# One more pair of k tiles of the last projection in seven products, its row sums made later

### What is the reference?

```python
def hybrid_layer(x, ...):
    ...
    o_a = from_heads(stick_breaking_attention(sb_q, sb_k, sb_v))      # 8 heads
    ...
    o_b = from_heads(chunk_causal_softmax_attention(q_mla, k_mla, v_mla))
    mixed = jnp.concatenate([o_a * jax.nn.silu(sb_gate), o_b * jax.nn.silu(mla_gate)], axis=-1)
    y = mixed @ w_out
    return x + rms_norm(y, post_norm_w)
```

### Which lines change?

The third entry of `SEVEN`, that of the last projection, takes three pairs of k tiles (2, 4, 6) in place of two (3, 5). The four steps of `out_acts` on VectorE move from turns 391, 392, 393 and 397 to turns 401, 402, 403 and 405, and the ScalarE copy between them from turn 395 to turn 404. Their tiles are 1536 columns wide in place of 1024 and lie in another part of `aux`. The first unit in seven products is now 406 (it was 408); the next pairs begin at 410 and 414.

```diff
 SEVEN = [dict(c=C_V + 2, which="A", quads=(0, 2, 4, 6), kept=0), dict(c=C_Q, which="B", quads=(3, 5), kept=1),
-         dict(c=C_OUT2 + 1, which="A", quads=(3, 5), kept=2)]
+         dict(c=C_OUT2 + 1, which="A", quads=(2, 4, 6), kept=2)]
...
-OUT_ACTS_AT = [FIRST[C_OUT2] + at for at in (-3, -2, -1, 3)]
+OUT_ACTS_AT = [FIRST[C_OUT2] + at for at in (7, 8, 9, 11)]
...
-                if u == OUT_ACTS_AT[3] - 2:
+                if u == OUT_ACTS_AT[3] - 1:
                     act.wait_ge(S["out_acts"], 1)
                     chunk_done(act, C_OUT2 - 1)
-                    nc.scalar.activation(out_sums(flat_b(hi)), out_sums(aux[:, H8:2 * H8]), ACT.Copy)\
+                    nc.scalar.activation(out_sums(flat_b(hi)), out_sums(aux[:, 4 * H8:5 * H8]), ACT.Copy)\
                         .then_inc(S["out_acts_hi"], 1)
...
             def out_acts(step):
 
                 n = 128 * OUT_PAIRS
-                room = aux[:, 3 * H8:3 * H8 + 4 * n]
+                room = aux[:, 5 * H8:5 * H8 + 4 * n]
...
-                sums_of = out_sums(aux[:, H8:2 * H8])
+                sums_of = out_sums(aux[:, 4 * H8:5 * H8])
```

### What does the profiler show before the change?

The page is one execution under the profiler, slowest core; times in us unless marked ns, Lnnn a source line. Parts: engine busy times, 40 slices in busy tenths (PEclk is TensorE's granted clock), DMA queues, the critical chain, the costliest instruction groups (busy, mean ns, idle before and its releaser), DMA issues.

```text
span 1250.7 us, 16238 instructions
## 1 busy us (share of the span) xinstructions
PE 1240.3 (99%) x5879; PEld 1032.3 (83%) x5879; DVE 929.0 (74%) x1471; ACT 804.7 (64%) x1257; POOL 204.8 (16%) x149
## 2 busy tenths in 40 slices
PE   9999999999999999999999999999999999999998
PEld 7888888888888888888788888889988888888886
DVE  5497998477786677898877775767688788577586
ACT  5798798865657556565666674447755555666553
POOL 1399999910000000000000010000000000000000
PEclk9999999999999999999999999999999999999999
DMA  9899998944566655667455555566655556654663
GB/s 347 267 255 247 274 249 250 268 165 140 183 198 188 186 184 185 203 187 218 156 162 153 165 155 191 182 191 166 195 169 168 168 156 198 192 161 152 185 200 136
DMA packets 133566, 243.86 MB, mean 195 GB/s; under 512 B 12144, under 2 KB 22512, under 8 KB 133360
## 3 DMA queue, kind: packets, MB, share of 16 engines
q1 hardware_dynamic: 129600, 229.40, 58.8%
q0 software_dynamic: 3600, 13.11, 5.3%
q10 hardware_dynamic: 288, 0.32, 0.1%
HBM read 227.60 MB, written 2.10 MB: 184 GB/s over the span
## 4 chain that ended last, share of the span: by engine, by line
PE 93%; DVE 2%; DMA 2%; ACT 2%; SPq 0%; issue 0%; DVEq 0%; ACTq 0%
PE PS L2059 26%; PE PS L2061 26%; PE PS L2060 26%; PE PS L2101 2%; PE PS L2103 2%; PE PS L2102 2%; PE PS L1969 2%; DMA w_raw<-in_a_w_in 2%; PE PS L1988 2%; PE PS L2271 1%; DVE w_lo L1243 1%; ACT w_hi L717 1%; PE PS L2167 0%; PE PS L2169 0%; PE PS L2168 0%
## 5 line engine op out<-in xcount | busy, mean ns | idle before, releaser
L717 ACT ACTIVATE w_hi<-w_raw 128x1024 fp32r<-128x1024 f32 (+2 forms) x383 | 393.0, 1029 | 313.9 <-PE PS L2061 262.3
L1243 DVE TENSOR_TENSOR w_lo<-w_raw,w_hi 128x1024 fp32r<-128x1024 f32 (+2 forms) x339 | 400.1, 1183 | 208.6 <-ACT w_hi L717 207.7
L2059 PE MATMUL PS<-w_hi,actA_hi 128*128 128x512 f32 x720 | 282.7, 393 | 1.0 <-DVE actA_lo L1475 0.7
L2061 PE MATMUL PS<-w_hi,actA_lo 128*128 128x512 f32 x720 | 280.6, 390 | 0.0
L2060 PE MATMUL PS<-w_lo,actA_hi 128*128 128x512 f32 x720 | 280.3, 389 | 0.0
L2059 PE MATMUL PS<-w_hi,actB_hi 128*128 128x512 f32 (+1 forms) x618 | 244.2, 395 | 0.0
L2061 PE MATMUL PS<-w_hi,actB_lo 128*128 128x512 f32 (+1 forms) x618 | 238.8, 386 | 0.0
L2060 PE MATMUL PS<-w_lo,actB_hi 128*128 128x512 f32 (+1 forms) x618 | 238.1, 385 | 0.0
L2059 PEld LDWEIGHTS PS<-w_hi,actA_hi 128*128 128x128 f32 x720 | 135.1, 188 | 29.7 <-issue 1.2
L2061 PEld LDWEIGHTS PS<-w_hi,actA_lo 128*128 128x128 f32 x720 | 135.2, 188 | 28.9
L2060 PEld LDWEIGHTS PS<-w_lo,actA_hi 128*128 128x128 f32 x720 | 135.2, 188 | 27.3
(11 more groups left out here) (419 smaller groups left out, 1609.6 us busy)
## 6 DMA issues: line engine op xcount, KB each, us to landing
w_raw<-in_a_w_in SPq DMA_DIRECT2D x95, 512.0 KB, 5.7
w_raw<-in_w_in SPq DMA_DIRECT2D x88, 512.0 KB, 3.7
w_raw<-in_w_kv SPq DMA_DIRECT2D x64, 512.0 KB, 3.9
w_raw<-in_b_w_in SPq DMA_DIRECT2D x64, 512.0 KB, 3.8
w_raw<-in_a_w_out SPq DMA_DIRECT2D x32, 512.0 KB, 3.8
w_raw<-in_b_w_out SPq DMA_DIRECT2D x32, 512.0 KB, 3.7
w_raw<-in_w_out SPq DMA_DIRECT2D x32, 512.0 KB, 4.3
tap_products<-tap_products POOLq DMA_DIRECT2D x25, 512.0 KB, 8.1
```

The costliest lines, as they stand in the source:

```text
L717: nc.scalar.activation(split_slot(u)[0][:, f:2 * w], w_raw[:, RAW_SLOT[u], f:2 * w], ACT.Copy)\
L1243: V.tensor_tensor(wl, w_raw[:, RAW_SLOT[u], f:2 * w], wh.bitcast(F32), ALU.subtract)\
L2059: T.matmul(bank, ah, wh[:, kk, :], start=(first or opens_last and tok == 1) and kk == 0, stop=False)
L2061: ins = T.matmul(bank, al, wh[:, kk, :], start=False, stop=last and kk == 1)
```

### What were the times without the change?

| what | before |
|---|---|
| time, median of 3 runs | 1252.89 us (1252.0 to 1253.61) |
| the profiled execution's own time | 1252.73 us |
| its span | 1250.7 us |
| TensorE (PE) busy | 1240.3 us, 99% |
| VectorE (DVE) busy | 929.0 us, 74% |
| ScalarE (ACT) busy | 804.7 us, 64% |
| chain of work that ended last, by engine | PE 93%, DVE 2%, DMA 2%, ACT 2% |
| granted TensorE clock, 1190 to 1200 us | 1.00 |
| busy from 1190 to 1200 us | PE 10.00, DVE 7.42, ACT 5.65 us |

### What was expected?

The prediction took TensorE to bound the kernel, busy in all of the stretch. A 4.2 us wait at unit 406 less 1.3 us of gain made 2.9 us more, for 1256.0 us, range 1253.4 to 1258.2.

### Faster or slower?

Change in run time: +0.45%.

The kernel became slower: 1258.05 us (median of 5 runs, 1256.78 to 1258.64), against 1252.0 us (1251.78 to 1253.61, 5 runs) for the kernel before on the same chip. The ratio is 1.0045, with a 95% interval from 1.0034 to 1.0056.

What follows compares the result with a forecast made beforehand.

Steps and rivals of the forecast that it cites:

- The gain: Last projection: three matmuls fewer, 0.68 us, and no 0.7 us TensorE wait for the last heads' gating; together 1.3 us.
- The wait: TensorE at unit 406, due at 10.9 us, waits about 4.2 us, once, for row sums ending at about 15.0 us.
- The reason given: Turns 402 and 403: VectorE uses up 1.50 us idle; ScalarE copies weight sums first, row sums 10.7 to 12.1 us.
- perhaps a little clock lost after the wait: TensorE behind the wait at unit 406: a possible small clock loss, given no size beside the 2.9 us sum.
- The forecast sum: Whole kernel: wait of 4.2 us less gain of 1.3 us, 2.9 us more.
- The way to no loss: VectorE and ScalarE nearer back to back, wait at most 2 us, kernel 1253.6 us; chance of within 0.2%: 0.34.

### Why was the prediction right, and where a size was off?

The main cause of the loss is one wait of TensorE. The change makes the row sums of the last projection in the four turns before the first unit that needs them, and that unit comes two units earlier than before. TensorE then sits idle for 4.6 us at unit 406, because VectorE has more work listed ahead of the last of these sums than time, and its clock, which falls to 1.2 GHz meanwhile, costs about 2.2 us more. With the change otherwise whole and the row sums one turn earlier the wait was 0.75 us, the clock stayed full, and the kernel took 1251.02 us against 1251.65 us before (ratio 0.9996, from 0.9987 to 1.0006); with the change as it is the ratio is 1.0045 (1.0034 to 1.0056).

- The gain was forecast as 1.3 us: three matmuls fewer (0.68 us), and an end to the 0.7 us that TensorE waited for the gating of the last heads, because the last step of the row sums no longer stood before that gating on VectorE. Both are there. The count of matmuls fell by three, and the wait is gone from the trace. With the third pair alone, and the sums in their old turns, that wait was 1.2 us, because the step grew from 1.22 to 1.75 us, and the time did not move (1251.83 us, ratio 1.0001).
- The wait was forecast as about 4.2 us, with the last step of the row sums on VectorE from 13.3 to 15.0 us after TensorE began unit 402. In the trace TensorE began unit 402 at 1177.39 us and was due at unit 406 at 1188.28 us, 10.9 us later as forecast; the step ran from 1190.92 to 1192.67 us, which is 13.5 to 15.3 us. So it ended 4.4 us after unit 406 was due, and another 0.36 us, which the sum had left out, passed before the first matmul at 1193.03 us. (The profile counts 4.59 us of idle time, from the end of the matmul before.)
- The reason given had two parts. One was VectorE's own work: its turns before the wait would run full, with the idle time used up. The trace bears this out, and it is the larger part: from the split of turn 401 on VectorE had 15.9 us of work up to the end of the last step, and 12.25 us until unit 406 was due, 3.6 us too few. The other part was the order of the lists: ScalarE's copy of the row sums behind the copies of the weight sums, behind that copy the half split (of unit 407, only half of whose weights are split there), and the last step behind the half split. The trace shows these in that order, with ScalarE idle until 1185.80 us and for another 0.46 us later, while the third step lay there finished since 1184.6 us; but it cost VectorE no more than 0.75 us of idle time. The row sums one turn earlier, with the copy ahead of the weight sums and the last step ahead of the half split, cut the wait by 3.84 us for a move of 2.72 us. That run moved both engines' work at once; a run that changes the order of ScalarE's list alone was not made.
- Neither part of the change is slow by itself. Two pairs with the late sums took 1250.51 us (ratio 0.9991, from 0.9981 to 1.0), since the first pair is then unit 408, which asks for the sums two units later; three pairs with the sums in their old turns took 1251.83 us (ratio 1.0001, from 0.9991 to 1.001).
- The term that was mis-sized is the clock, which the forecast passed over as "perhaps a little clock lost after the wait". It measured about 2.2 us, near half the wait: eleven steps from one matmul to the next at 0.43 us, or nearly so, in place of 0.23 us. With the wait filled with 18 matmuls that nothing reads, the sums came as late as ever, the clock stayed at 1.00, and the kernel took 1254.5 us (ratio 1.0022), about 2.9 us less than the change.
- The sum in the trace, from before to after: 0.93 us less for the gating (the 0.7 us wait, and 0.2 us around it), 0.68 us less for three matmuls, 4.75 us more from the matmul before unit 406 to its first one (4.98 us in place of one step of 0.23 us), 2.3 us more for the next twelve steps (5.01 us in place of twelve times 0.227 us), 0.27 us more for the gap before unit 414. These make 5.7 us. The span grew by 5.2 us; the profiled execution after was already 0.46 us ahead at turn 396 (ScalarE's split at 1160.58 against 1161.04 us), before the change acts.
- The forecast sum was 2.9 us of loss; the medians differ by 6.05 us and the spans of the two traces by 5.2 us, about twice as much, for the clock above all and for the 0.36 us before the first matmul. The forecast time, 1256.0 us, was 2 us too low, and that the measured 1258.05 us lies just inside the top of the range, 1258.2 us, is in part luck: the forecast had started from 1252.89 us, 0.9 us above the 1252.0 us that five runs of the kernel before gave, and two of the five runs of the change lie above the range. The way to no loss that was named, engines running nearer to back to back so that the wait stays at 2 us or less, did not come about: VectorE was back to back from 1176 us to the end of the last step but for 0.75 us, and was late nonetheless.

### What carries over to other kernels?

Before work is moved closer to its reader, write down in the order of each engine's list what stands between the two, and let the idle time of that stretch alone pay for it; here an engine with 74% busy time over the whole span had no room in four turns. What the reader does not need yet belongs behind what it waits for: with the last step ahead of the half split and of the low part of the weight differences, 2.57 us no longer stood in its way. An operation whose input is ready still waits behind one that waits in its engine's list; here that cost at most 0.75 us. And a wait as long as the 4.6 us here has to be priced with the matmuls that run at the lower clock behind it, 2.2 us here.

### What was not expected of the hardware?

- The clock's loss after one wait: about 2.2 us behind 4.6 us of idle time, with the granted clock at 0.50 from 1191 us on, while TensorE sat idle, and back at 1.00 from 1198 us on. TensorE's waits of 0.75 us (row sums one turn earlier) and of 1.5 us (at the end of the kernel) left it at 1.00. No wait of TensorE in these runs lies between 1.5 and 4.6 us, so where it begins to cost is open.
- Matmuls that nothing reads kept the clock up, and the first real matmul followed the end of VectorE's last step within 0.06 us (1192.47 to 1192.53 us). From idle it took 0.36 us (change) and 0.37 us (sums one turn earlier, where the clock was full), so this is not the clock. It is not the idle time by itself either: behind the 0.7 us wait for the gating of the last heads, in the kernel before, the first matmul followed the end of VectorE's operation within 0.06 us too (1173.16 to 1173.22 us). What it is no run here tells.
